# First modulation units ahead of the small inputs on SyncE's queue, small inputs on ScalarE's queue

### What does this kernel compute?

```python
silu_c = jax.nn.silu(c)
silu_cc = jax.nn.silu(c_ctx)
for i in range(DEPTH):
    ...
    sh1, sc1, g1, sh2, sc2, g2 = jnp.split((silu_c @ ada_w[i] + ada_b[i])[:, None, :], 6, axis=-1)
    ...
    h = modulate(rmsnorm(x, norm_mix[i]), sh1, sc1)
    ...
    x = x + g1 * y
    x = x + g2 * swiglu(modulate(rmsnorm(x, norm_ffn[i]), sh2, sc2),
                        ffn_w_gate[i], ffn_w_up[i], ffn_w_down[i])
return rmsnorm(x, final_norm)
```

### What does the change do?

The transfers of the condition (8 KB), the constants (128 KB) and the vectors (81.5 KB) are no longer issued by SyncE but by ScalarE, the first two ahead of its first wait, the vectors after its first table load. SyncE's queue begins with the units.

```diff
-        sp.dma_start(c_row[0:2 * KD, :], cond[0:1, :, :].rearrange("p a (k n) -> (p a k) n", n=P)).then_inc(in_cond, 16)
-        sp.dma_start(const[:], consts).then_inc(in_const, 16)
         ada_in(0)
         ada_in(1)
-        sp.dma_start(vecs[:], vec).then_inc(in_vec, 16)
         ada_in(2)
         ada_in(3)
         sp.dma_start(dkv[:], w_dkv).then_inc(in_dkv, 16)
@@
+        act.dma_start(c_row[0:2 * KD, :], cond[0:1, :, :].rearrange("p a (k n) -> (p a k) n", n=P)).then_inc(in_cond, 16)
+        act.dma_start(const[:], consts).then_inc(in_const, 16)
         act.wait_ge(start_set, 1)
         table_of(0, ACT.Silu)
+        act.dma_start(vecs[:], vec).then_inc(in_vec, 16)
         act.wait_ge(cond_mm, 1)
         act.wait_ge(zero_set, 2)
```

### Where does the old version spend its time?

One profiled execution on the slowest core, in us unless ns is written; L12 is line 12 of the kernel. 1 busy time (PEld: TensorE's weight loads), 2 busy tenths in 40 slices (PEclk: granted clock), 3 DMA queues, 4 the chain that ended last, 5 costly groups with the idle time before them and its releaser, 6 DMA issues.

```text
span 486.8 us, 10351 instructions; the slowest of 8 cores (483.5 to 486.8 us)
## 1 busy us (share of the span) xinstructions
PE 457.7 (94%) x3820; PEld 424.7 (87%) x3820; DVE 252.7 (52%) x612; ACT 110.9 (23%) x260; POOL 25.8 (5%) x49
## 2 busy tenths in 40 slices
PE   7989999999799999999998788999999999999994
PEld 6778897566479999999997788999999999999993
DVE  2487688776665557665642331677733243441112
ACT  3443547434244220101020000000012100102000
POOL 0110100101001000100000000000000000000000
PEclk9999999999899999999998999999999999999997
DMA  7999999999999999999999999999999999999931
GB/s 214 315 337 333 332 319 332 321 338 325 336 310 287 326 331 330 335 323 337 330 332 336 326 340 331 330 338 326 339 325 333 336 335 332 335 333 333 333 111 44
DMA packets 22450, 152.83 MB, mean 314 GB/s; under 512 B 2416, under 2 KB 3840, under 8 KB 4352
## 3 DMA queue, kind: packets, MB, share of 16 engines
q1 hardware_dynamic: 16640, 110.21, 69.2%
q0 software_dynamic: 5760, 41.95, 25.4%
HBM read 151.62 MB, written 0.52 MB: 313 GB/s over the span
## 4 chain that ended last, share of the span: by engine, by line
PE 80%; DMA 10%; DVE 3%; issue 2%; another core or an unknown queue 2%; ACT 1%; DVEq 0%; SPq 0%; ACTq 0%; POOLq 0%
PE ps L782 61%; DMA ada_ring<-ada 5%; DMA xt<-x_all 5%; PE ps L502 3%; PE ps L690 2%; PE ps L518 2%; PE ps L719 1%; DVE ada_ring L1095 1%; PE ps L443 1%; PE ps L697 1%; PE ps L804 1%; PE ps L712 1%; PE ps L529 1%; PE ps L542 1%
## 5 line engine op out<-in xcount | busy, mean ns | idle before, releaser
L782 PE MATMUL ps<-h,wx 128*128 128x131 f32 (+2 forms) x1312 | 148.6, 274 | 0.0
L782 PEld LDWEIGHTS ps<-h,wx 128*128 128x128 f32 x1312 | 147.8, 190 | 0.0
L1095 DVE SCALAR_TENSOR_TENSOR ada_ring<-ada_ring,cs_l 128x1024 f32<-128x1024 f32 x80 | 94.8, 1220 | 5.8 <-DMA ada_ring<-ada 5.6
L782 PE MATMUL ps<-hid,wx 128*128 128x128 f32 (+1 forms) x512 | 58.6, 275 | 5.1 <-DMA wx<-stream 4.1
L782 PEld LDWEIGHTS ps<-hid,wx 128*128 128x128 f32 x512 | 57.8, 191 | 5.6 <-issue 5.6
L782 PE MATMUL ps<-h,wk 128*128 128x131 f32 (+2 forms) x480 | 54.3, 274 | 0.0
L782 PEld LDWEIGHTS ps<-h,wk 128*128 128x128 f32 x480 | 54.1, 190 | 0.0
L1335 DVE SCALAR_TENSOR_TENSOR x<-ps,mods,x 128x130 f32<-128x130 f32 (+1 forms) x32 | 11.2, 351 | 72.4 <-PE ps L782 71.7
L1050 ACT ACTIVATE gate_s<-gate_r 128x130 f32<-128x130 f32 (+1 forms) x44 | 17.7, 403 | 128.6 <-DVE gate_r L1353 128.4
L782 PE MATMUL ps<-hid,wk 128*128 128x130 f32 (+1 forms) x320 | 38.7, 283 | 5.7 <-DMA wk<-stream 5.7
L782 PEld LDWEIGHTS ps<-hid,wk 128*128 128x128 f32 x320 | 37.9, 198 | 6.4 <-issue 6.4
(11 more groups left out here) (175 smaller groups left out, 408.1 us busy)
## 6 DMA issues: line engine op xcount, KB each, us to landing
wx<-stream SPq DMA_DIRECT2D x61, 1024.0 KB, 39.1
ada_ring<-ada POOLq DMA_DIRECT2D x40, 1024.0 KB, 14.7
wk<-stream SPq DMA_DIRECT2D x25, 1024.0 KB, 38.3
ada_ring<-ada SPq DMA_DIRECT2D x8, 1024.0 KB, 17.1
xt<-x_all SPq DMA_DIRECT2D x5, 1024.0 KB, 24.4
uq_w<-attn_w SPq DMA_DIRECT2D x1, 2048.0 KB, 34.9
dq_w<-attn_w SPq DMA_DIRECT2D x1, 1024.0 KB, 28.6
dkv<-w_dkv SPq DMA_DIRECT2D x1, 768.0 KB, 17.1
```

What stands on the lines that cost most here:

```text
L782: last = mm(ps[:, g % BANKS, 0:cols], weight(), a, start=k == 0, stop=k == len(parts) - 1)
L1095: STT(out=row, in0=row, scalar=1.0, in1=cs[0][:], op0=ALU.mult, op1=ALU.mult, accum_out=mods[:, col:col + 1]).then_inc(ada_d, 1)
```

### How long did it take before?

| | |
|---|---|
| time, median of 3 runs | 484.65 us (483.83 to 485.05) |
| the profiled execution | 488.33 us, span 486.8 us |
| TensorE matmul busy | 457.7 us, 94% of the span |
| VectorE, ScalarE busy | 252.7 us, 110.9 us |
| DMA | 152.83 MB, mean 314 GB/s |
| chain that ended last | PE 80%, DMA 10%, DVE 3% |

### What was expected?

The prediction took two chains side by side, the fill of SBUF and an otherwise full TensorE, as the bound; 484.65 us less 0.4 us for the earlier fill gave 484.2 us, in a range of 482.8 to 485.5 us.

### What happened to the run time?

The kernel now needs 1.1% more time.

The kernel after the change takes 489.56 us in the median of 6 runs (489.06 to 490.73), the kernel before 484.26 us in the median of 6. The ratio is 1.0111, with a 95% interval from 1.0098 to 1.0124. The profiled execution of before (488.33 us) lies 4 us above its kernel's median, so the two first traces stand closer together than the times do. A pair of traces whose kernels were measured together stands further down.

The account below looks back on a forecast made before the run.

Parts of the forecast that it names:

- if they land about 1 us later: At the start: constants sharing engines with the units, transpose near 5.5 us, first unit turned some 0.6 us later than before.
- The strongest way to the other side: Constants and condition held back 3 us or more, 1.2 us slack used up: 486.6 us; slower by over 0.3%: 0.15.
- The chunks come no later: Chunks of x come no later than before, so TensorE's waits for them absorb most of some 0.6 us delay.
- 1.2 us as the slack of a late start: TensorE's 1.2 us of waiting for chunks of x, said to take up most of its later start.
- 5.7 us of waits for weights: TensorE's total wait for later weights, which the fill's 0.4 us earlier start was expected to reach.
- The gain of the earlier fill: SBUF fill starting about 0.4 us earlier, reaching chunks of x and later weights; 0.4 us off the time.

### Why was the prediction wrong?

The prediction said 484.2 us with a range of 482.8 to 485.5 us and gave 0.67 to no change. The kernel took 489.56 us, 1.1 per cent more than before. The main cause of the outcome: the constants, 128 KB that TensorE needs before anything else that it reads from memory, landed 11.5 us after their issue instead of 2.4 us, because the change put 4 MB of units of the modulation matrix beside them on the same DMA engines. With the constants and the condition put back ahead of the units, and all else of the change kept, the ratio to the kernel before was 0.9998 (0.9964 to 1.0032).

- **The step that failed: "if they land about 1 us later".** The prediction named the mechanism, constants held back because they share the DMA engines with the units, but put its size at about 1 us without a reason; the traces of the slowest cores show 9.1 us. From 4 to 8 us the constants' queue passed 26 packets beside 132 of the units', and from 8 to 12 us 150 beside 153, where a row of the units is 8 KB and one of the constants 1 KB. That it is sharing and not ScalarE's queue was measured: with the units held until the constants had landed, TensorE's transpose of the condition, its first work on the constants, started at 4.5 us in the median of the cores, as before. That kernel took 488.53 us in a single run, 0.8 us above the kernel before measured with it. With all transfers on SyncE's queue and the constants behind three units, the loss was there without a second queue (ratio 1.0123, 1.0050 to 1.0196).
- **The strongest way to the other side was the right one, and sized too small.** The prediction had a rival: the constants held back by 3 us or more, and 486.6 us. They were held back 9.1 us, and TensorE's start slipped from 4.5 to 12.3 us in the median of the cores. The chance of 0.15 for slower rested on the guess of 1 us.
- **"The chunks come no later" failed, and so did 1.2 us as the slack of a late start.** The prediction let TensorE's waits for chunks of x take up a late start, and took the chunks to come when they came before. But SyncE's later issues wait for TensorE and VectorE, so a late TensorE makes transfers late: the chunk of x issued at 18.87 us before was issued at 26.89 us. The slack lay elsewhere and was larger. Before 165 us TensorE waited 9.5 us in the kernel before, mean of the cores, for units, chunks of x, VectorE and ScalarE; in the kernel after 5.8 us beside its wait for the constants. So 3.7 us of a late start can be taken up. With the constants behind one unit, TensorE started 4.1 us late, its other waits were 5.8 us too, and the ratio was 0.9971. A start 7.8 us late leaves 4.1 us over, most of the 5.3 us that the kernel after lost. (The prediction also counted 5.7 us of waits for weights, which is one row of the view; with its second row the kernel before waits 9.8 us for them on its slowest core.)
- **The gain of the earlier fill was there and was given back.** By 20 us a core had received 5.31 MB against 4.87 before, 0.44 MB or 1.3 us at 332 GB/s (the rate of a full slice of the page), more than the 0.4 us that the prediction subtracted. From 85 to 105 us the kernel after received 5.63 MB against 6.60, which is 0.97 MB less, and from 105 to 165 us 19.07 against 19.84. The start of that is a gap: weights issued behind VectorE's late rows of the modulation went out 6.36 us later, and the DMA engines carried 156 GB/s from 90 to 95 us, where the kernel before had 328.
- **How the loss reaches the end has two readings.** In two kernels measured together, the kernel after and the kernel before with one pacing wait fewer (one weight transfer no longer waits for VectorE; its ratio to the kernel before is 1.0000), TensorE was 6.2 us late at the first attention scores (89.9 against 83.7 us), 6.2 us late at the end of the attention's output projection (162.1 against 155.9), and the kernel 5.8 us slower (488.4 and 482.6 us): the lateness is passed on. From the scores to that projection's end both took 72.2 us, so the gap at 90 to 95 us delayed nothing there. Behind it TensorE's waits for weights could have taken up more, as they were 7.4 us in the faster kernel, yet they only shrank to 6.4 us. Here the other reading comes in: the kernel after had received 97.61 MB by 300 us against 99.45 MB, 1.84 MB or 5.5 us less at 332 GB/s, so the weights were late as well. Whether they were late because of the gap or because a late TensorE frees their slots late, no run tells.

Shown is that the late constants cause the loss, and that they are late through sharing. That a start up to about 4 us late is taken up in TensorE's waits is read from the traces and agrees with the ratios. That missing bytes carry the rest isn't shown: taking the same pacing wait out of the kernel after only moved the gap from 90 to 95 us to 95 to 105 us, and left the time at 487.19 and 488.69 us beside 487.99 and 488.87 us. By what rule two queues share an engine stays open in part. From about 8 us the packets pass one for one on the slowest cores, with rows of 8 KB (153 to 150 from 8 to 12 us) and with the units in rows of 2 KB (115 to 111 from 8 to 9 us), and the shorter rows brought the constants in after 6.8 us instead of 10.7 us in the median of the cores; but in the first microseconds, from 4 to 6 us, nearly all packets were the units' (79 to 9 with rows of 8 KB), which no run explains.

### What carries over to other kernels?

A small transfer that everything waits for belongs ahead of the large ones in time, not on a queue of its own beside them: issued at the same 1.51 us, it landed after 2.4 us when issued ahead of them and after 11.5 us beside 4 MB. When a change moves what starts the chain, add up all waits that the late engine has further on, not one of them: here 3.7 us of a late start were free and the rest was paid. Follow the waits of the issuing engine too, as a late consumer makes later transfers late. Before hurrying a transfer, look whether its reader waits for it; here that wait was 0.40 us, while the transfer pushed aside was the one TensorE started with.

### What did the runs show that I had not expected?

- 128 KB on a second hardware queue took 9.1 us longer beside four 1 MB transfers, with a share of the engines' time of 1.4% from 4 to 8 us. The Trainium skill, in "DMA: Bandwidth & Descriptors", section "Queues, rings and completion order", has each DMA engine take turns between the queues it has work for, draining a whole packet of typically 9 to 17 descriptors from one before it switches. The profile counts single rows, so it doesn't show the size of a turn. Even turns agree with its counts from 8 to 12 us (153 and 150); those from 4 to 8 us (132 and 26) don't.
- Behind other transfers on its own queue a small transfer was late too: behind three units and the vectors, the constants issued at 4.25 us landed near 16.9 us on the slowest core. The 3.2 MB ahead of them are 9.7 us at 332 GB/s, but no byte moved before 2 us, the rate was 205 GB/s from 2 to 4 us and 260 to 295 after it, and by 17 us the core had received 4.07 MB, so some of what was issued behind the constants was moved before they had landed.
- A start of TensorE 4.1 us late cost nothing measurable (0.9971), one of 7.8 us 1.1 per cent.
